# The transposing DMA transfers issued by SyncE instead of ScalarE

## The diff under test

The two functions that issue the transposing transfers move from ScalarE's program to SyncE's, with the same waits. In SyncE's loop the transfer of `hn` comes first in the iteration, and that of `hb` last, after the state stores.

```diff
@@ scalar_program
-            def transpose_n(q):
-                i = tile_of[q]
-                j = q - q0[i]
-                e.wait_ge(a_hn1, q - 3)
-                e.wait_ge(pe_b, 8 * (i - 1))
-                e.dma_start_transpose(out=hnT[i % 2][:, :, j * 128:(j + 1) * 128],
-                                      in_=hn[q % 2][:, :]).then_inc(d_tn[q % 2], 16)
-
-            def transpose_h(q):
-                e.wait_ge(a_hb, 2 * q + 2)
-                e.wait_ge(pe_g, 2 * q)
-                e.dma_start_transpose(out=hbT[:, :, :], in_=hb[:, :]).then_inc(d_to, 16)
...
                     conv0(n)
-                if n >= 4 and n in tr_at and n_by_dma(tr_at[n]):
-                    transpose_n(tr_at[n])
                 if n in g_at:
                     tanh(g_at[n])
...
                 if n in w_at:
                     cast_h(w_at[n])
-                    if o_by_dma(w_at[n]):
-                        transpose_h(w_at[n])
                 if n < NU:
...
@@ sync_program (the two functions, unchanged, stand here now)
             for n in range(4, NALL):
                 i, c = n // 4, n % 4
+                if n < NU and n in tr_at and n_by_dma(tr_at[n]):
+                    transpose_n(tr_at[n])
                 if n < NU:
                     for q in norm_at.get(n + 1, []):
                         load_xn(q)
                 if n >= 6 and n - 2 in w_at:
                     store_y(w_at[n - 2])
                 if n in w_at:
                     load_xo(w_at[n] + 2)
                 if n % 4 == 1:
                     load_p(i)
                 if n < NU:
                     states(n)
+                if n in w_at and o_by_dma(w_at[n]):
+                    transpose_h(w_at[n])
             store_y(NQ - 1)
```

## What the kernel has to compute

```python
def layer(h, p, conv_hist, pool_hist, pos, ...):
    hn = rmsnorm(h, g_mix)
    hA, bA, cA, zA, vB, zB = split(hn @ w_in)          # 1024 -> 3072
    u = cA * hA
    yA = bA * causal_conv3(u) * silu(zA)               # 512 channels
    pooled = trailing_mean(vB, window 2/4/8/16) - vB   # 4 groups of 128
    yB = (pooled @ pool_w) * pool_scale * silu(zB)
    h = h + concat(yA, yB) @ w_out
    gate = sigmoid(rmsnorm(h, g_ple) @ w_ple_gate)
    h = h + (p @ w_ple) * gate
    return h, last 2 rows of u, last 15 rows of vB
y = rmsnorm(h, g_final)
```

## Baseline

| what | us |
|---|---|
| median time of 3 runs (lowest, highest) | 714.56 (713.86, 715.60) |
| time of the profiled execution | 715.15 |
| its span on the slowest core (spans of the 8 cores: 700.8 to 713.5) | 713.5 |
| TensorE busy in matmuls | 640.1 (90%) |
| ScalarE busy | 349.0 (49%) |
| VectorE busy | 340.7 (48%) |
| GpSimd busy | 273.5 (38%) |
| mean granted TensorE clock, cores from lowest to highest | 0.967 to 0.981 of full |

### One profiled run, no edit

How to read it: one execution, slowest core, us unless ns; L and a number is a source line. 1 busy time by engine, 2 the same in 40 slices (tenths; PEclk the granted TensorE clock), 3 DMA queues, 4 the chain that set the end, 5 groups by cost and what they waited for, 6 DMA issues and landing times.

```text
span 713.5 us, 11030 instructions; the slowest of 8 cores (700.8 to 713.5 us)
## 1 busy us (share of the span) xinstructions
PE 640.1 (90%) x3162; PEld 299.6 (42%) x3224; DVE 340.7 (48%) x590; ACT 349.0 (49%) x582; POOL 273.5 (38%) x311
## 2 busy tenths in 40 slices
PE   2868884899999999999999999999999999979873
PEld 1324431344444444444444444444444444444531
DVE  3266624445454554454445444555455544554532
ACT  4345505354555555555555555555555444444341
POOL 2043434252254226433643354434543354234321
PEclk9979997999999999999999999999999999999997
DMA  8988355822454544444253455443423222224301
GB/s 248 325 285 265 110 171 195 243 107 90 104 147 119 119 119 130 136 110 118 71 186 99 103 111 135 119 119 114 145 78 77 83 99 72 75 77 98 63 31 60
DMA packets 80042, 92.02 MB, mean 129 GB/s; under 512 B 60000, under 2 KB 60768, under 8 KB 79984
## 3 DMA queue, kind: packets, MB, share of 16 engines
q1 hardware_dynamic: 32464, 79.51, 33.9%
q10 hardware_dynamic: 47520, 11.80, 10.8%
HBM read 62.02 MB, written 17.48 MB: 111 GB/s over the span
## 4 chain that ended last, share of the span: by engine, by line
PE 78%; DMA 6%; issue 5%; POOL 3%; DVE 3%; ACT 2%; SPq 2%; another core or an unknown queue 0%; DVEq 0%; POOLq 0%; ACTq 0%
PE PB L391 41%; PE PB L463 16%; PE PB L448 13%; DMA xn<-xp 4%; PE PB L477 4%; PE PB L403 1%; POOL xo L992 1%; DMA hbT<-hb 1%; POOL woutb L996 1%; PE TR L410 1%; PE PB L435 1%; DMA xo<-w_gate 1%; DVE xo L751 1%; ACT hb L560 1%; ACT th L582 0%
## 5 line engine op out<-in xcount | busy, mean ns | idle before, releaser
L391 PE MATMUL PB<-hnT,winA 128*128 128x512 bf16 (+1 forms) x1104 | 242.3, 372 | 7.7 <-DVE tB L829 5.5
L941 POOL TENSOR_TENSOR st<-st,nh 128x1 f32<-128x1 f32 x99 | 56.6, 572 | 270.3 <-DVE st L719 145.6
L391 PEld LDWEIGHTS PB<-hnT,winA 128*128 128x128 bf16 x1120 | 106.8, 100 | 125.2 <-issue 15.8
L463 PE MATMUL PB<-wgb,hbT 128*128 128x512 bf16 x514 | 122.3, 389 | 9.2 <-DVE hbT L744 6.3
L391 PE MATMUL PB<-hnT,winB 128*128 128x512 bf16 (+1 forms) x567 | 119.3, 361 | 0.6
L448 PE MATMUL PB<-woutb,yT 128*128 128x512 bf16 x511 | 117.5, 379 | 1.5 <-DVE yT L840 0.8
L992 POOL TENSOR_TENSOR xo<-xo,th 128x1024 f32<-128x1024 f32 x33 | 77.6, 2352 | 52.2 <-DVE th L758 46.9
L463 PEld LDWEIGHTS PB<-wgb,hbT 128*128 128x128 bf16 x528 | 52.1, 100 | 72.9 <-issue 15.6
L391 PEld LDWEIGHTS PB<-hnT,winB 128*128 128x128 bf16 x576 | 53.7, 98 | 60.4
L448 PEld LDWEIGHTS PB<-woutb,yT 128*128 128x128 bf16 x528 | 51.5, 98 | 62.2 <-issue 0.9
L751 DVE TENSOR_TENSOR xo<-PB,xo 128x512 f32<-128x512 f32 x66 | 45.4, 691 | 66.3 <-PE PB L448 63.2
(11 more groups left out here) (95 smaller groups left out, 567.7 us busy)
## 6 DMA issues: line engine op xcount, KB each, us to landing
xn<-xp SPq DMA_DIRECT2D x32, 512.0 KB, 5.9
xo<-xp SPq DMA_DIRECT2D x32, 512.0 KB, 3.7
yp<-xo SPq DMA_DIRECT2D x32, 512.0 KB, 2.9
xo<-w_in SPq DMA_DIRECT2D x9, 512.0 KB, 6.8
pin<-ppT SPq DMA_DIRECT2D x8, 512.0 KB, 5.2
yT<-w_in SPq DMA_DIRECT2D x6, 512.0 KB, 6.8
xo<-w_gate SPq DMA_DIRECT2D x6, 512.0 KB, 6.7
th<-w_in SPq DMA_DIRECT2D x3, 512.0 KB, 9.5
```

Source lines behind the costliest of these rows:

```text
L391: mm = e.matmul(dst[:, 0:n], lhsT=wts[:, c, k, r * 128:(r + 1) * 128], rhs=src[:, k, 0:n], start=(k == 0), stop=(k == 7))
L463: mm = e.matmul(b[:, :], lhsT=hbT[:, k, :], rhs=wgb[:, k, hf * 512:(hf + 1) * 512], start=(k == 0), stop=(k == 7))
L941: e.tensor_tensor(out=col, in0=col, in1=nh[:, :], op=ALU.pow).then_inc(done, 1)
```

## On the chip

The kernel needs nearly the same time, 0.49% more.

The changed kernel takes 716.6 us (median of 16 runs) where the kernel before took 713.4 in the same comparison. The ratio is 1.0049, with a 95% interval of 1.0034 to 1.0063: slower by 3.5 us, between 2.4 and 4.5.

The account below looks back on a forecast made before the run. The prediction took TensorE to bound the kernel where the change acts. Plus 1.1 us at the last hbT transfer, minus about half a microsecond of other waits, gave 714.56 + 0.6, or about 715.0 us, between 712.5 and 718.5.

Parts of the forecast that it names:

- likeliest outcome: Whole kernel: time within 0.3% of the kernel before, chance 0.67; faster had 0.13, slower 0.20.
- TensorE bounds the middle: Between 180 and 560 us TensorE is busy 377.62 of 380.00 us; ScalarE's savings shorten it by at most a microsecond or two.
- hbT still lands in time in the ordinary iterations: Before the gate matmuls: hbT typically lands 3.1 us after issue, about 2 us spare; SyncE should be idle then.
- the hnT transfer, the next xn load and the yp store behind it slip by 2 to 3 us: In SyncE's queue behind hbT: these slip 2 to 3 us, but their data are wanted an iteration or more later.
- the last hb transfer waits behind the state store and costs TensorE time: Last prompt tile: issue moves from 623.9 to 625.0, TensorE's wait grows from 1.06 to about 2.1 us.
- the sum: Whole kernel: plus 1.1 us at the last hbT, minus about half a microsecond elsewhere, 714.56 + 0.6, about 715.0.
- half a microsecond of other waits going away: Credit in the total, place not given: about half a microsecond of other waits subtracted from the added 1.1 us.
- The feared way to the slow side: Shared queue: every hbT lands at 5.5 us; with another microsecond of queueing, 1.4 us times 24, near 748 us.

## Afterwards

### Why the prediction was right in its range and wrong in its likeliest outcome

The main cause: in the changed order the last hbT transfer of the last prompt tile, which brings the transposed rows that the next gate matmuls read, stands behind a state store that waits for ScalarE's copy of VP. It leaves 1.46 us after its rows are complete, TensorE waits 2.0 us for it instead of about 0.65, and on 5 of 8 cores in the profile the granted clock then falls to half, so the 16 gate matmuls take 5.30 us instead of 3.61. With all hb transfers put ahead of the state stores, and still issued by SyncE in its one queue, the ratio to the kernel before was 0.9999 (0.9981 to 1.0016) instead of 1.0049 (1.0034 to 1.0063). With that one transfer alone put ahead it was 1.0008 (0.9978 to 1.0038), and the wait was back at about 0.65 us on six cores of eight and at most 1.11.

- That TensorE bounds the middle, so that freeing ScalarE of the issues gains nothing: right. With all hb transfers ahead of the state stores, and ScalarE still free of every issue, the time was that of the kernel before, 713.0 us against 713.5. The freed time became waits for TensorE.
- That hbT still lands in time in the ordinary iterations, because SyncE stands idle when its rows are ready: right. It left 5.09 us ahead of its matmuls, as before, and landed 3.2 us after its issue.
- That the hnT transfer, the next xn load and the yp store behind it slip by 2 to 3 us, unharmed: right that no harm came of it (TensorE was busy for all 380.00 us between 180 and 560), but right in size for the store alone, 2.4 us. The hnT transfer left 4.4 us earlier than before, and the xn load 16.8 us later, because SyncE no longer runs ahead to it while the rows hb are being made.
- That the last hb transfer waits behind the state store and costs TensorE time: right as a mechanism, forecast as 1.06 growing to 2.1 us. It ended at 2.0, but 1.06 was the exception of the one core read; seven cores waited about 0.65, so the term was 1.3 rather than 1.1.
- The step that failed is the sum: it priced the added wait as wait alone, and it credited half a microsecond of other waits going away, a gain that no run shows clear of noise. What the wait does to the clock was left out, 1.7 us on each core where it falls. The forecast was 0.6 us and a result within 0.3% at odds of two in three; measured were 3.5 us, 0.49%. (714.56 + 0.6 is 715.2, put down as 715.0.)
- That 715.0 came within 1.6 us of the 716.6 measured, inside the range given, is partly luck: the forecast started from 714.56, the median of three runs, and the median of 16 was 713.4. By the added time alone it was low by nearly 3 us.
- The feared way to the slow side, transfers in a shared queue landing at their slowest, did not happen: the worst hbT landing was 3.8 us, against 5.5 before.

The cost of the clock could have been read in the trace of the kernel before. Near its end, on core 6, stand these two lines:

```profile
682.97 0.22 PE L435 MATMUL PB<-tB,pwb 128*128 128x128 bf16 x1 [2.21 <-DVE tB L821]
683.20 5.25 PE L463 MATMUL PB<-wgb,hbT 128*128 128x512 bf16 x16
```

Behind this wait of 2.21 us the 16 gate matmuls took 5.13 to 6.48 us on all eight cores, against 3.61 at the full clock; on this core the granted clock was 0.50 from 684 to 686.

Of the change's interval, 2.4 to 4.5 us, wait and clock explain 3.0 on a core whose clock falls. Why the clock falls on five cores and not on three after equal waits isn't shown by any run here; that the slowest cores were among the five was seen in one profile only.

The Trainium skill describes the pattern (TensorE: Matmul & The Clock Gate, section "HAM oscillation — how this bites in real kernels"): a wait for a DMA between short bursts of matmuls throws the clock back, and the next burst starts cold; the waits of its example are longer than this one. The trace of the changed kernel agrees on five of the eight cores, with 5.30 us for 16 matmuls behind a 2.0 us wait, and does not on the other three, with 3.61 us behind the same wait.

### What to carry to other kernels

A transfer moved into an in-order queue inherits every wait that stands ahead of it in program order; look at the rare iterations (the last tile, the state stores), not only at the steady one. The price of a TensorE wait is not the wait alone: look at the granted clock behind it, which the trace of the kernel before may already show. Before crediting a change with freeing an engine, ask who waits for that engine; here nobody did.

### What the runs showed of the hardware that was not expected

- Equal waits of about 2.0 us were followed by half clock on 5 of 8 cores and by full clock on 3. In the same place no core of 8 fell after 1.2 to 1.6 us of wait, and seven did after 3.05 to 3.62 us. The length of the wait alone doesn't decide: one gate group later, behind waits of 1.5 to 1.9 us for VectorE's copy into hbT, the clock fell on one core each of four of the six kernels, the kernel before among them (gate groups of 4.95 to 5.30 us).
- The transposing transfers landed no later in the shared queue. hnT, now issued right behind hbT and ahead of the loads, had a median landing of 3.1 us, against 5.2 when ScalarE issued it beside SyncE's loads; the yp store, now behind these transfers and the xn load, went from 2.9 to 5.2 us.
- One issue of a transposing transfer occupied SyncE for 1.22 us, about as long as ScalarE (1.25).
